# Merge stage in tiles of 512 tokens instead of 256, and two SSM operations moved from GpSimd to VectorE, in a hybrid attention and S5 encoder block

**Profiler page.** How to read it: one execution, slowest core, us unless ns; L and a number is a source line. 1 busy time by engine, 2 the same in 40 slices (tenths; PEclk the granted TensorE clock), 3 DMA queues, 4 the chain that set the end, 5 groups by cost and what they waited for, 6 DMA issues and landing times.

```text
span 2925.5 us, 44015 instructions; the slowest of 8 cores (2898.5 to 2925.5 us)
## 1 busy us (share of the span) xinstructions
PE 2072.6 (71%) x14250; PEld 1387.4 (47%) x14352; DVE 1172.1 (40%) x2088; ACT 1111.2 (38%) x2279; POOL 580.8 (20%) x580
## 2 busy tenths in 40 slices
PE   4766899401134442478888889269999999999998
PEld 2444322100022221256666667156777776767766
DVE  4555222543488884533333333113332322323322
ACT  2333488423366666533333332012332222332222
POOL 1000000155588886001111111500000000000000
PEclk9889799755555565689999999679999999999999
DMA  5111000000000002511111111880100001100000
GB/s 138 52 58 37 1 1 1 22 0 0 1 1 1 1 1 31 92 53 62 60 59 59 58 59 44 155 133 33 52 33 30 30 30 37 51 30 30 30 30 30
DMA packets 41839, 118.80 MB, mean 41 GB/s; under 512 B 4624, under 2 KB 8208, under 8 KB 41616
## 3 DMA queue, kind: packets, MB, share of 16 engines
q1 hardware_dynamic: 24048, 87.15, 8.6%
q0 software_dynamic: 17568, 28.84, 6.5%
HBM read 111.25 MB, written 33.55 MB: 49 GB/s over the span
## 4 chain that ended last, share of the span: by engine, by line
PE 54%; issue 11%; DVE 9%; ACT 8%; DMA 8%; POOL 7%; another core or an unknown queue 1%; DVEq 0%; SPq 0%; ACTq 0%; POOLq 0%
PE psum L258 53%; ACT arena L269 6%; POOL arena L272 6%; DVE arena L272 5%; DMA arena<-x 3%; ACT arena L284 2%; DMA arena<-x2s 2%; PE psum L261 2%; DMA arena<-w_glu 1%; POOL arena L297 1%; DVE arena L738 1%; DMA arena<-w_fg 1%; DVE arena L276 1%; DMA arena<-w_in 1%
## 5 line engine op out<-in xcount | busy, mean ns | idle before, releaser
L258 PE MATMUL psum<-arena 128*128 128x256 bf16 (+4 forms) x13002 | 1985.0, 312 | 444.4 <-POOL arena L272 194.1
L258 PEld LDWEIGHTS psum<-arena 128*128 128x128 bf16 (+1 forms) x13104 | 1304.1, 103 | 1097.5 <-issue 688.2
L272 DVE TENSOR_TENSOR arena<-psum,arena 128x256 f32<-128x256 f32 (+6 forms) x1344 | 635.1, 486 | 1164.0 <-PE psum L258 871.6
L272 POOL TENSOR_TENSOR arena<-arena 128x511 bf16<-128x511 f32 (+4 forms) x448 | 511.9, 1158 | 1267.6 <-DVE arena L276 560.1
L269 ACT ACTIVATE arena<-psum 128x256 f32<-128x256 f32 (+4 forms) x956 | 399.4, 436 | 857.9 <-PE psum L258 786.3
L269 ACT ACTIVATE arena<-arena 128x512 f32<-128x512 f32 (+5 forms) x678 | 416.2, 636 | 474.3 <-DVE arena L272 285.7
L261 PE MATMUL psum<-arena 128*128 128x128 bf16 x1248 | 117.0, 240 | 401.6 <-DVE arena L272 188.1
L261 PEld LDWEIGHTS psum<-arena 128*128 128x128 bf16 x1248 | 89.6, 106 | 433.3 <-issue 428.7
L280 DVE SCALAR_TENSOR_TENSOR arena<-arena 128x512 f32<-128x512 f32 (+3 forms) x129 | 149.3, 1158 | 127.2 <-POOL arena L272 105.7
L284 ACT COPY arena<-psum 128x128 bf16<-128x128 bf16 (+3 forms) x240 | 96.5, 426 | 229.5 <-PE psum L258 161.3
L272 DVE TENSOR_TENSOR arena<-arena 128x16 bf16<-128x16 f32 (+4 forms) x248 | 134.9, 547 | 100.0 <-POOL arena L272 53.2
(11 more groups left out here) (17 smaller groups left out, 42.9 us busy)
## 6 DMA issues: line engine op xcount, KB each, us to landing
arena<-x SPq DMA_DIRECT2D x64, 512.0 KB, 4.6
x2s<-arena SPq DMA_DIRECT2D x32, 512.0 KB, 3.1
arena<-x2s SPq DMA_DIRECT2D x32, 512.0 KB, 5.4
y<-arena SPq DMA_DIRECT2D x32, 512.0 KB, 3.0
arena<-w_in POOLq DMA_DIRECT2D x24, 256.0 KB, 15.8
arena<-w_fd POOLq DMA_DIRECT2D x22, 256.0 KB, 68.4
arena<-w_fg POOLq DMA_DIRECT2D x16, 256.0 KB, 23.5
arena<-w_fu POOLq DMA_DIRECT2D x16, 256.0 KB, 45.4
```

Source lines behind the costliest of these rows:

```text
L258: return lambda: PE.matmul(out, lhsT=lhsT, rhs=rhs, start=start, stop=stop)
L272: return lambda: eng.tensor_tensor(out=out, in0=in0, in1=in1, op=op)
```

**Timings so far.**

| what | value |
|---|---|
| time, median of 2 | 2915.87 us (2914.63 to 2917.12) |
| profiled execution | 2926.52 us, span of its slowest core 2925.5 us |
| 0 to 520 us, projections and attention | PE busy 395 us |
| 720 to 1180 us, rest of tables, scan stage | PE busy 159, DVE 314, ACT 273, POOL 351; granted clock 0.53 |
| 1310 to 1830 us, most of the merge | PE busy 451, DVE 195, ACT 162, POOL 86; granted clock 0.93 |
| 1930 to 2925 us, feed-forward | PE busy 939; granted clock 0.99 |
| one group in the scan stage | GpSimd's runs of six start at 900.35 and 910.58 us |
| waits of PE for ACT, 1340 to 1840 us | 58.4 us in 13 waits, longest 6.0 us |

**Reference program.**

```python
h = rmsnorm(x); q,k,v,u,g_attn,g_ssm = split(h @ w_in)        # x: (8, 4096, 1024) f32, one batch row per core
attn = windowed_gqa(rope(q), rope(k), v, sink)
# bidirectional S5, 32 groups x 16 channels, 64 complex states per group and direction
lam_bar = exp(lam * dt); b_bar = (lam_bar - 1) / lam * b
h_f, h_b = scan(lam_bar, u @ b_bar) forward, and backward
ssm = gelu(Re((h_f + h_b) @ c) + d * u); ssm = ssm * sigmoid(ssm @ w_glu)
merged = sigmoid(g_attn) * (attn @ w_attn_branch) + sigmoid(g_ssm) * (ssm @ w_ssm_branch)
x = x + merged @ w_out
x = x + (silu(h2 @ w_ffn_gate) * (h2 @ w_ffn_up)) @ w_ffn_down   # h2 = rmsnorm(x)
y = rmsnorm(x)
```

**Modification.** The products `pbt` of the table builder go from GpSimd to DVE, and so does the add in `stage_M1` for direction 0. The merge takes 512 tokens at a time. The norm of one 128-token row and its transposes now stand together, in blocks 1, 3, 5 and 6. The residual is no longer kept from the norm: each row of x is loaded again into one of two buffers, the sum is formed in it, and it is stored from there.

```diff
--- before.py
+++ after.py
@@ -639,7 +639,7 @@
                 ca = cA[:, g0:g0 + 8, :].unsqueeze(2).to_broadcast([128, 8, 8, 16])
                 cb_ = cB[:, g0:g0 + 8, :].unsqueeze(2).to_broadcast([128, 8, 8, 16])
             P.op("dve", tt(DV, pa, ksel(tA, dg0, k0, rev), ca, ALU.mult), reads=["T0", "T1", "T4", "T5", "T2", "T3", "BB1", "BB2", "CT1", "CT2"], writes=["pa"])
-            P.op("pool", tt(PL, pbt, ksel(tB, dg0, k0, rev), cb_, ALU.mult), reads=["T0", "T1", "T4", "T5", "T2", "T3", "BB1", "BB2", "CT1", "CT2"], writes=["pbt"])
+            P.op("dve", tt(DV, pbt, ksel(tB, dg0, k0, rev), cb_, ALU.mult), reads=["T0", "T1", "T4", "T5", "T2", "T3", "BB1", "BB2", "CT1", "CT2"], writes=["pbt"])
             P.op("dve", tt(DV, dst[:, g0:g0 + 8, :].rearrange("p g (s h) -> p g s h", s=8), pa, pbt, ALU.add),
                  reads=["pa", "pbt"], writes=[("tabs", d, g0, id(dst))])
 
@@ -727,7 +727,10 @@
             rv = (lambda a: a[:, ::-1]) if d == 1 else (lambda a: a)
             P.op("dve", tt(DV, Aa[:], pS, rv(cT[:]), ALU.mult), reads=[("pb", 4 + 2 * d), ("cT", pp, d)], writes=[("Aa", pp, d)])
             P.op("dve", tt(DV, Bb[:], pSp, rv(sT[:]), ALU.mult), reads=[("pb", 5 + 2 * d), ("sT", pp, d)], writes=[("Bb", pp, d)])
-            P.op("pool", tt(PL, Aa[:], Aa[:], Bb[:], ALU.add), reads=[("Aa", pp, d), ("Bb", pp, d)], writes=[("Aa", pp, d)])
+            if d == 0:
+                P.op("dve", tt(DV, Aa[:], Aa[:], Bb[:], ALU.add), reads=[("Aa", pp, d), ("Bb", pp, d)], writes=[("Aa", pp, d)])
+            else:
+                P.op("pool", tt(PL, Aa[:], Aa[:], Bb[:], ALU.add), reads=[("Aa", pp, d), ("Bb", pp, d)], writes=[("Aa", pp, d)])
 
         def stage_M2(g, d):
             dg = d * 32 + g
@@ -839,60 +842,56 @@
             P.disabled = True
 
         TB = 256
-        hT5 = [V(R4 + i * 4096, [8, TB], BF16) for i in range(2)]
-        sgt = [V(R4 + 8192 + i * 512, [TB], BF16) for i in range(2)]
-        t12 = [V(R4 + 9216 + i * 1024, [TB], F32) for i in range(2)]
-        mgT = V(R4 + 11264, [8, TB], BF16)
-        x2t = [V(R4 + 15360 + i * 4096, [1024], F32) for i in range(2)]
-        xnb[0] = [xn, V(R4 + 23552, [1024], BF16)]
-        NT2 = L // TB
-
-        def b1_pre(n2):
-            for sub in range(2):
-                i = n2 * 2 + sub
-                norm_pre(x_d[i * 128:(i + 1) * 128, :], (n2 % 2) * 2 + sub, sub)
-
-        def b1_tr(n2):
-            for sub in range(2):
-                norm_tr(sub, hT5[n2 % 2][:, :, sub * 128:(sub + 1) * 128], 6 + sub, ("hT5", n2 % 2, sub), C("g1T"))
-
-        b1_pre(0)
-        b1_tr(0)
-        for n2 in range(NT2):
-            cs = slice(n2 * TB, (n2 + 1) * TB)
-            hh = hT5[n2 % 2]
-            hk = [("hT5", n2 % 2, 0), ("hT5", n2 % 2, 1)]
+        TB1 = 512
+        hT5 = [V(R4 + i * 8192, [8, TB1], BF16) for i in range(2)]
+        sgt = [V(R4 + 16384 + i * 1024, [TB1], BF16) for i in range(2)]
+        t12 = [V(R4 + 18432 + i * 2048, [TB1], F32) for i in range(2)]
+        mgT = V(R4 + 22528, [8, TB1], BF16)
+        x2t = [V(R4 + 30720 + i * 4096, [1024], F32) for i in range(2)]
+        xnb[0] = [xn, V(R4 + 38912, [1024], BF16)]
+        NT5 = L // TB1
+
+        def b1_pre(n5, subs):
+            for sub in subs:
+                i = n5 * 4 + sub
+                norm_pre(x_d[i * 128:(i + 1) * 128, :], sub, sub % 2)
+                norm_tr(sub % 2, hT5[n5 % 2][:, :, sub * 128:(sub + 1) * 128], 6 + sub % 2, ("hT5", n5 % 2, sub), C("g1T"))
+
+        b1_pre(0, range(4))
+        for n5 in range(NT5):
+            cs = slice(n5 * TB1, (n5 + 1) * TB1)
+            hh = hT5[n5 % 2]
+            hk = [("hT5", n5 % 2, sub) for sub in range(4)]
             for mo in range(8):
                 for br in range(2):
                     pg = bank(br)
                     for k in range(8):
-                        P.op("pe", mm(pg[:, 0:TB], wg[:, k, (br * 8 + mo) * 128:(br * 8 + mo + 1) * 128], hh[:, k, :], k == 0, k == 7),
+                        P.op("pe", mm(pg, wg[:, k, (br * 8 + mo) * 128:(br * 8 + mo + 1) * 128], hh[:, k, :], k == 0, k == 7),
                              reads=hk + wk_all("wg", 8), writes=[("pb", br)])
-                    P.op("act", act(sgt[br][:], pg[:, 0:TB], AF.Sigmoid), reads=[("pb", br)], writes=[("sgt", br)])
+                    P.op("act", act(sgt[br][:], pg, AF.Sigmoid), reads=[("pb", br)], writes=[("sgt", br)])
                     pb_ = bank(2 + br)
                     wbr, src, wkey = (wab, attnT, "wab") if br == 0 else (wsb, yT, "wsb")
                     for ki in range(4):
-                        P.op("pe", mm(pb_[:, 0:TB], wbr[:, ki, mo * 128:(mo + 1) * 128], src[:, ki, cs], ki == 0, ki == 3),
+                        P.op("pe", mm(pb_, wbr[:, ki, mo * 128:(mo + 1) * 128], src[:, ki, cs], ki == 0, ki == 3),
                              reads=wk_all(wkey, 4), writes=[("pb", 2 + br)])
-                    P.op("dve", tt(DV, t12[br][:], pb_[:, 0:TB], sgt[br][:], ALU.mult),
+                    P.op("dve", tt(DV, t12[br][:], pb_, sgt[br][:], ALU.mult),
                          reads=[("pb", 2 + br), ("sgt", br)], writes=[("t12", br)])
                 P.op("pool", tt(PL, mgT[:, mo, :], t12[0][:], t12[1][:], ALU.add),
                      reads=[("t12", 0), ("t12", 1)], writes=[("mgT", mo)])
-                if n2 + 1 < NT2 and mo == 1:
-                    b1_pre(n2 + 1)
-                if n2 + 1 < NT2 and mo == 5:
-                    b1_tr(n2 + 1)
-            for sub in range(2):
-                i = n2 * 2 + sub
-                slot = (n2 % 2) * 2 + sub
+                if n5 + 1 < NT5 and mo in (1, 3, 5, 6):
+                    b1_pre(n5 + 1, [(1, 3, 5, 6).index(mo)])
+            for sub in range(4):
+                i = n5 * 4 + sub
+                xb = x2t[sub % 2]
+                P.dma(dma(xb[:], x_d[i * 128:(i + 1) * 128, :]), writes=[("x2t", sub % 2)], semkey="x2r%d" % (sub % 2))
                 for half in range(2):
                     po_ = bank(4 + half)
                     for k in range(8):
                         P.op("pe", mm(po_, mgT[:, k, sub * 128:(sub + 1) * 128], wout[:, k, half * 512:(half + 1) * 512], k == 0, k == 7),
                              reads=[("mgT", k)] + wk_all("wout", 8), writes=[("pb", 4 + half)])
-                    P.op("dve", tt(DV, x2t[sub][:, half * 512:(half + 1) * 512], po_, xs4[slot][:, half * 512:(half + 1) * 512], ALU.add),
-                         reads=[("pb", 4 + half), ("xs", slot)], writes=[("x2t", sub)])
-                P.dma(dma(x2_d[i * 128:(i + 1) * 128, :], x2t[sub][:]), reads=[("x2t", sub)], writes=[("x2d", i)], semkey="x2w%d" % sub)
+                    P.op("dve", tt(DV, xb[:, half * 512:(half + 1) * 512], po_, xb[:, half * 512:(half + 1) * 512], ALU.add),
+                         reads=[("pb", 4 + half), ("x2t", sub % 2)], writes=[("x2t", sub % 2)])
+                P.dma(dma(x2_d[i * 128:(i + 1) * 128, :], xb[:]), reads=[("x2t", sub % 2)], writes=[("x2d", i)], semkey="x2w%d" % (sub % 2))
         P.barrier()
         PHASE[0] += 1
         if PHASE[0] >= KSTOP:
@@ -915,6 +914,8 @@
         load_w(wfg_d, wfg, DFF, 8, "wfg")
         load_w(wfu_d, wfu, DFF, 8, "wfu")
         load_w(wfd_d, wfd, 1024, NMF, "wfd")
+
+        NT2 = L // TB
 
         def b2_pre(n2):
             for sub in range(2):
```

**Outcome.** The kernel now needs 3.2% more time.

The changed kernel takes 3015.4 us at the median against 2918.8 before: 1.0325 times the time before, 95% interval 1.0299 to 1.035, so slower by 3.2%. The prediction said 3025 us, 2970 to 3065. In some executions of every kernel here the cores of one die run at a lower granted clock and the time is some per cent longer; the medians count all executions, the ratios and the traces only the others.

The account below looks back on a forecast made before the run. The prediction took the merge to be bound by TensorE and the cause of the slowdown. Its terms, -12 +69 +64 -16 +5, sum to +110 us, for 3025 us, range 2970 to 3065.

Parts of the forecast that it names:

- the second load of x: Merge: x load queued behind the previous row's store; TensorE waits about 3.4 us in each tile's third and fourth rows, +64 us.
- the add of the scan stage: Scan stage: the moved add is off the longest cycle (four GpSimd products, then output matmuls), so only contention, +5 us.
- Norm and transposes together: Merge: TensorE waits out each row's norm, 28 holes of 5.5 us, 154 us against 85 before, +69 us.
- Table builder: SSM tables: three DVE operations, about 3.9 us, replace a 4.43 us builder call, over 32 calls -16 us.
- Wider matmuls: Merge: 107 ns per 256 columns instead of 114 gives back at most 20 us; taken as -12 us.
- The strongest way to the other side: Merge: norm holes mostly replace idle time and x loads land early, about 2890 us; faster by over 2% given 0.02.

**Why the prediction was right, and where a term failed.**

The main cause: in the changed merge TensorE waits out the norm of each 128-token row (such a wait is called a hole below), because the row's transposes stand right behind it in TensorE's order, and its clock is lower for a while after nearly each wait. With those transposes moved one output block behind the norm, and nothing else changed, the kernel took 2843.9 us, 2.7% under the kernel before, where the changed kernel takes 3015.4, 1.0325 times the time before, and the merge 545.5 us instead of 720.5. The prediction named these holes and the second load of x as what would outweigh the gains, for 3025 us. Two terms of its sum failed: the add of the scan stage, which had the wrong sign, and the start of the merge, which it left out.

The terms below are differences of stages by the median of the eight cores, with those of the slowest cores where they differ.

- **Norm and transposes together: predicted +69 us (28 holes of 5.5 us, less 85 for the 15 holes before), measured about +71, about +81 on the slowest cores.** Moving the transposes alone takes 164 us from the merge (175 on the slowest cores); with the loads of x moved ahead as well, the same move is worth 164 (180). So a hole cost 5.9 us (164 by 28), up to 6.4 on the slowest cores, where the prediction took 5.5. The wait is 4.0 us, as predicted; the slow matmuls behind it cost 1.9 us, up to 2.6, where it took 1.5. The matmuls of two blocks took mostly 12.2 us behind a hole and 10.5 without one, and behind the hole the granted clock fell to 0.50 for about two microseconds. The granted clock of the whole stage is 0.88 with the holes and 0.97 without, of the 2.4 GHz level. The Trainium skill, in "TensorE: Matmul & The Clock Gate", What's actually happening, says that the lower clock is the default and activity releases it; the traces agree: in the SSM tables, from 640 to 720 us, TensorE is busy 6.85 us of 80 and the granted clock is 0.50. The kernel before had 15 holes of another kind, TensorE waiting for sigmoids queued behind two norms: 59 us of waits (67.4 on its slowest core) and slow matmuls behind them. No run removed those alone. Worked out from the merge of 579 us before and of 490 with the transposes later and the loads ahead, and the two smaller terms below that also lie between these, they cost an estimated 93 us, where 85 was predicted (15 times 5.5 is 82.5).
- **Start of the merge: not in the prediction, measured +9 us.** Four norms, each followed by its transposes, stand ahead of the first matmul where two stood: from the last GLU matmul to the first gate matmul it is 23.0 us instead of 14.1.
- **The second load of x behind the store: predicted +64 us, measured +53.** With three buffers and the loads issued ahead of the output matmuls, the merge is 53 us shorter, with the norm's holes in place or gone (50 and 55 on the slowest cores). In one tile the two holes are 4.2 and 2.1 us, where 3.4 and 3.4 were predicted. The x traffic was the same in that run, so it is the order in the queue that costs, not the bytes.
- **Table builder: predicted -16 us, measured -20.** The tables end 20 us earlier. The three DVE operations of a call now take 3.8 us (24 of them in 30.30 us), where DVE took 2.56 us and waited 1.88 for GpSimd.
- **The scan stage's add: predicted +5 us, measured -19. This step failed.** The prediction held that the add is off the stage's longest cycle, which it took to be GpSimd's four products and the output matmuls, and that moving it would only add contention. In the kernel before, GpSimd is busy with its four products and two adds for 8.9 to 9.0 us of the 10.3 of a group, and the rest is a wait, 1.29 us for the first scan in the group read here. Its second add runs beside that scan. The single instructions, read from narrow windows of DVE and of GpSimd:

```profile
908.09 2.28 DVE L738 TENSOR_TENSOR_SCAN arena<-arena 128x512 f32<-128x512 f32 x1
910.30 1.19 DVE L738 TENSOR_TENSOR_SCAN arena<-arena 128x512 f32<-128x512 f32 x1
```

```profile
907.58 1.71 POOL L272 TENSOR_TENSOR arena<-arena 128x512 f32<-128x512 f32 x1
```

  The add ends at 909.29, and the scan 1.08 us later, at 910.37; GpSimd's next product starts at 910.58. The next scan, free of GpSimd at its start, takes 1.19 us. In the changed kernel GpSimd has one add less, its last operation of a group is over before the scans, and both take 1.2 us. So the adds did sit on the cycle, in two ways: as part of GpSimd's own work, which falls from 8.9 to 7.8 us per group, and because the scan, on which GpSimd's next product waits, waited one of them out. No run tells the two shares apart. With that add alone moved, a group takes 9.67 us instead of 10.29, over 32 groups 20 us; the gain ends there because DVE, with 1.55 us more to do, then has no idle time left. The Trainium skill, in "SBUF — State Buffer", SBUF: two separate sides, says that DVE and GpSimd share a port pair as an exclusive lock, taken by a DVE operation with two SBUF inputs, and that the loser waits for the whole instruction. The trace agrees: 2.28 us is the rest of the add, 1.20, and a scan of 1.1.
- **Wider matmuls: predicted -12 us, measured about -5.** In the last tile, which has no norm in it, a block of 256 tokens took 2.62 us and one of 512 takes 5.17; 0.07 us in each of 64 blocks. The prediction took 114 ns for a matmul of 256 columns from one row, and in that tile it is 109 (2.62 us by 24).

These add to +71 +9 +53 -20 -19 -5, and -3 in the feed-forward: +86, and the medians of the cores' spans differ by 87. By the times it is 97 us (3015.4 less 2918.8), where the prediction had 110. That it came so near is in part luck: three terms were too low by 18 us together (norm 2, start 9, wider matmuls 7), and four too high by 42 (loads 11, tables 4, scan stage 24, feed-forward 3). The strongest way to the other side, holes that only replace other idle time, did not come about: TensorE waited 183 us in the merge where it had waited 86.

The tile of 512 tokens itself costs nothing beyond its start. With the transposes one block later and the loads ahead, the kernel takes 2791.8 us, 0.9545 times the kernel before, and the merge 490.6 us. So the changed merge held a gain of 96 us over the 586.4 before, and gave 230 away. Only 5 us of that gain are from wider matmuls; the rest is that the 15 holes of the kernel before are gone. There two norms stood back to back ahead of a sigmoid; now there is one, in a block of 5.2 us, and ACT needs about 4 us for it. Whether the tile of 256 tokens would gain as much with its two norms in separate blocks, no run shows.

**What to carry to other kernels.**

An engine that runs in program order waits where its instruction stands, so work that depends on a long chain through other engines belongs at least that chain's length behind it: here 4 us, one block. The same holds for a DMA queue: a load written behind a store that waits for a result is issued only after that result, however early its buffer is free. And when operations move between VectorE and GpSimd, look at what runs beside them; an operation that seems to be off the critical path can hold up one that is on it.

**What the runs showed of the hardware.**

- A scan of 512 f32 elements takes 1.2 us free, and 2.28 us when a GpSimd add of 128x512 f32 that began 0.5 us earlier is still running. GpSimd's add takes 1.26 us in the merge, and 1.7 us in the scan stage when it begins while a DVE operation on SBUF operands runs.
- DVE's products that read PSUM were not stretched beside GpSimd: 0.67 us each in the scan stage in both kernels. The add of two SBUF operands on DVE took 1.55 us there, for the same number of elements. The add itself seems not to be slow: in the changed kernel it began at 906.08, GpSimd's product ran until 907.08, and the add ended 0.55 us after that, while a DVE operation on twice the elements took 1.21 us in the tables.
- Holes of 3.8 us on TensorE were followed by slower matmuls nearly each time: on the slowest core 48 matmuls of 512 columns took more than 11.6 us behind 12 of 14 holes, up to 12.9, and 10.5 us behind the other two and where there was no hole.
- The granted clock fell only at the end of a hole or behind it: 1.00 in the hole and 0.50 some 2 us after its end in one place of the changed kernel, 0.96 in a hole of 4.0 us and 0.50 in the 1.9 us behind it in the kernel before.
